# A decoder layer on one core: attention steps spaced wider, and compression's first layer with its operands exchanged

## The diff under test

First layer of compression: the weights of a matmul were a 128x128 tile of w1, and 62 block rows moved (2 x 2 x 16 x 3 = 192 matmuls, for keys and values apart). Now the weights are the block rows of keys and values side by side (2 x 64 columns, two of each 64 zero), and 256 columns of w1 move (16 x 3 for each of keys and values, 96 matmuls). The result then has block rows on partitions, so it is turned by two transposes and a copy before the second layer, and the second layer stands four turned heads later. `b_hi` and `b_lo` are made by one instruction each in place of two. The host lays w1 out anew (`hidden_tiles`).

Attention: transposes follow the scores by two pair steps and values by three, in place of one and two. No ring is made deeper.

```diff
--- before.py
+++ after.py
@@ -129,7 +129,7 @@
         late = m.late()
         onehot = late.take("onehot", [BUCKETS + 1, BIAS_L])
         brow = late.take("brow", [HEADS, BIAS_L])
-        blk = late.take("blk", [P, 2, LP, GROUPS, N_CMP])
+        blk = late.take("blk", [P, LP, 2, DH])
         qf = m.late().take("qf", [P, QT, HEADS, QK])
         w_raw = sb("w_raw", [P, 2, D])
         w_hi = sb("w_hi", [P, 2, D], F32R)
@@ -137,10 +137,11 @@
         cT = sb("cT", [P, 2, S])
 
         pairs = m.mla_values().take("pairs", [P, 2, GROUPS, S])
-        b_hi = sb("b_hi", [P, 2, LP, GROUPS, N_CMP], F32R)
-        b_lo = sb("b_lo", [P, 2, LP, GROUPS, N_CMP], F32R)
+        b_hi = sb("b_hi", [P, LP, 2, DH], F32R)
+        b_lo = sb("b_lo", [P, LP, 2, DH], F32R)
         w2 = sb("w2", [P, 2, HT, DH])
-        hid = sb("hid", [P, 2, HT, GROUPS * N_CMP])
+        hid_rows = sb("hid_rows", [P, CMP_HID])
+        hid = sb("hid", [P, HT, 2, DH])
         posT = sb("posT", [P, LP])
         g1 = sb("g1", [P, KD])
         qkvg = sb("qkvg", [P, 3])
@@ -158,7 +159,6 @@
         trig = sb("trig", [P, 2, QT, HALF])
         kpart = sb("kpart", [P, 4, QT, HALF])
         krot = sb("krot", [P, QT, ROPE])
-        spare = sb("spare", [P, 256])
 
         x_in = [sem(f"x_in{t}") for t in range(QT)]
         w_in = [sem("w_in0"), sem("w_in1")]
@@ -173,6 +173,7 @@
             sem("blk_ok"), sem("bhi_ok"), sem("blo_ok"), sem("hid_ok"), sem("cmp_mm"), sem("cmp_ok"))
         lat_sq, lat_var, lat_std, lat_rs, lat_ok, latT_mm, latT_ok = (
             sem("lat_sq"), sem("lat_var"), sem("lat_std"), sem("lat_rs"), sem("lat_ok"), sem("latT_mm"), sem("latT_ok"))
+        hidT_mm, hidT_ok = sem("hidT_mm"), sem("hidT_ok")
         b_mm, b_row = sem("b_mm"), sem("b_row")
         b_out, b_rep, b_tile, pair_ok = m.b_out, m.b_rep, m.b_tile, m.pair_ok
         neg_ok, eye_ok, ones_ok = sem("neg_ok"), sem("eye_ok"), sem("ones_ok")
@@ -304,7 +305,7 @@
 
                                 act.wait_ge(lat_sq, c * QT + t)
                             act.wait_ge(rows_a, t + 1)
-                            act.activation(spare[:, 0:hi - lo], m.rows[:, t, lo:hi], ACT.Square,
+                            act.activation(hid_rows[:, 0:hi - lo], m.rows[:, t, lo:hi], ACT.Square,
                                            accum_out=stat[:, 4, t:t + 1] if c == 0 else m.lsum[:, t:t + 1]
                                            ).then_inc(lat_sq, 1)
                 if j == 2:
@@ -319,16 +320,14 @@
                     act.wait_ge(rows_v, QT)
                     act.activation(m.gate[:, :, :], m.rows[:, :, R_G:ROW_W], ACT.Exp, scale=-1.0).then_inc(gate_e, 1)
                 if j == 6:
-                    for c in range(2):
-                        act.wait_ge(blk_ok, GROUPS * (c + 1))
-                        act.activation(b_hi[:, c].rearrange("p l g n -> p (l g n)"),
-                                       blk[:, c].rearrange("p l g n -> p (l g n)"), ACT.Copy).then_inc(bhi_ok, 1)
+                    act.wait_ge(blk_ok, 2 * GROUPS + 1)
+                    act.activation(b_hi[:, :, :, :], blk[:, :, :, :], ACT.Copy).then_inc(bhi_ok, 1)
 
             for c in range(3):
                 act.wait_ge(latT_mm, c + 1)
                 act.activation(m.latT[:, c, :], psum[:, c, :], ACT.Copy, scale=qkvg[:, c:c + 1]).then_inc(latT_ok, 1)
 
-            act.wait_ge(blo_ok, 2)
+            act.wait_ge(blo_ok, 1)
             act.wait_ge(b_out, 16)
             for t in range(QT):
                 act.wait_ge(up_mm, t + 1)
@@ -341,8 +340,8 @@
             for c in range(2):
 
                 act.wait_ge(tile_mm, H0 + 4 * (c + 1))
-                act.activation(hid[:, c, :, :], psum[:, 6 + c, 0:HT * GROUPS * N_CMP].rearrange(
-                    "p (h n) -> p h n", h=HT), ACT.Gelu).then_inc(hid_ok, 1)
+                act.activation(hid_rows[c * DH:(c + 1) * DH, :], psum[c * DH:(c + 1) * DH, 6 + c, 0:CMP_HID],
+                               ACT.Gelu).then_inc(hid_ok, 1)
             for u in range(0, 2 * HEADS, 2):
                 act.wait_ge(qkT_mm, u + 1)
                 act.activation(turned(u), psum[0:QK, u % UP_BANKS, :], ACT.Copy).then_inc(qkT_a, 1)
@@ -449,12 +448,13 @@
             def blocks():
 
                 dve.wait_ge(pair_ok, 128)
+                dve.memset(blk[:, :, :, GROUPS * N_CMP:DH], 0.0).then_inc(blk_ok, 1)
                 for c in range(2):
                     for g in range(GROUPS):
                         raw = pairs[:, c, g, :]
                         raw = bass.AP(tensor=raw.tensor, offset=raw.offset,
                                       ap=[raw.ap[0], [2, LP], [CMP_STRIDE, N_CMP]])
-                        dve.tensor_tensor(blk[:, c, :, g, :], raw, posT[:, :].unsqueeze(2).to_broadcast([P, LP, N_CMP]),
+                        dve.tensor_tensor(blk[:, :, c, g * N_CMP:(g + 1) * N_CMP], raw, posT[:, :].unsqueeze(2).to_broadcast([P, LP, N_CMP]),
                                           ALU.add).then_inc(blk_ok, 1)
 
             for j in range(N_COLS):
@@ -486,12 +486,9 @@
                 if j == 5:
                     blocks()
                 if j == 6:
-                    for c in range(2):
-                        dve.wait_ge(bhi_ok, c + 1)
-                        dve.tensor_tensor(b_lo[:, c].rearrange("p l g n -> p (l g n)"),
-                                          blk[:, c].rearrange("p l g n -> p (l g n)"),
-                                          b_hi[:, c].rearrange("p l g n -> p (l g n)").bitcast(F32), ALU.subtract
-                                          ).then_inc(blo_ok, 1)
+                    dve.wait_ge(bhi_ok, 1)
+                    dve.tensor_tensor(b_lo[:, :, :, :], blk[:, :, :, :], b_hi[:, :, :, :].bitcast(F32), ALU.subtract
+                                      ).then_inc(blo_ok, 1)
 
             dve.wait_ge(latT_mm, 3)
             for t in range(QT):
@@ -510,12 +507,15 @@
             for u in range(1, HEADS, 2):
                 dve.wait_ge(qkT_mm, u + 1)
                 dve.tensor_copy(turned(u), psum[0:QK, u % UP_BANKS, :]).then_inc(qkT_v, 1)
-            dve.wait_ge(cmp_mm, 1)
-            dve.tensor_copy(m.kcT[0:DH, :], psum[0:DH, 6, 0:N_CMP]).then_inc(cmp_ok, 1)
-            dve.tensor_copy(m.kcT[DH:P, :], psum[DH:P, 6, 0:N_CMP]).then_inc(cmp_ok, 1)
-            dve.wait_ge(cmp_mm, 2)
-            dve.tensor_copy(m.vc[:, :], psum[0:N_CMP, 7, 0:GROUPS * DH]).then_inc(cmp_ok, 1)
+            dve.wait_ge(hidT_mm, 1)
+            dve.tensor_copy(hid[:, :, :, :].rearrange("p h c n -> p (h c n)"), psum[:, 6, 0:HT * P]).then_inc(hidT_ok, 1)
             for u in range(HEADS + 1, 2 * HEADS, 2):
+                if u == HEADS + 5:
+                    dve.wait_ge(cmp_mm, 1)
+                    dve.tensor_copy(m.kcT[0:DH, :], psum[0:DH, 7, 0:N_CMP]).then_inc(cmp_ok, 1)
+                    dve.tensor_copy(m.kcT[DH:P, :], psum[DH:P, 7, 0:N_CMP]).then_inc(cmp_ok, 1)
+                    dve.wait_ge(cmp_mm, 2)
+                    dve.tensor_copy(m.vc[:, :], psum[0:N_CMP, 6, 0:GROUPS * DH]).then_inc(cmp_ok, 1)
                 dve.wait_ge(qkT_mm, u + 1)
                 dve.tensor_copy(turned(u), psum[0:QK, u % UP_BANKS, :]).then_inc(qkT_v, 1)
 
@@ -598,14 +598,14 @@
 
                 for half in range(2):
                     i = H0 + 2 * t + half
-                    c, h = t // 2, t % 2
+                    c = t // 2
                     pe.wait_ge(wlo_ok, i + 1)
-                    pe.wait_ge(blo_ok, c + 1)
-                    for n in range(KD):
-                        l = half * KD + n
-                        for o, (w, x) in enumerate(((w_hi, b_hi), (w_hi, b_lo), (w_lo, b_hi))):
-                            mm = pe.matmul(psum[:, 6 + c, h * GROUPS * N_CMP:(h + 1) * GROUPS * N_CMP],
-                                           w[:, i % 2, n * P:(n + 1) * P], x[:, c, l, :, :].rearrange("p g n -> p (g n)"),
+                    pe.wait_ge(blo_ok, 1)
+                    for n in range(4):
+                        l = 8 * (t % 2) + 4 * half + n
+                        for o, (x, w) in enumerate(((b_hi, w_hi), (b_lo, w_hi), (b_hi, w_lo))):
+                            mm = pe.matmul(psum[:, 6 + c, 0:CMP_HID], x[:, l].rearrange("p c n -> p (c n)"),
+                                           w[:, i % 2, n * CMP_HID:(n + 1) * CMP_HID],
                                            start=(l == 0 and o == 0), stop=(l == LP - 1 and o == 2))
                     mm.then_inc(tile_mm, 1)
             pe.wait_ge(upq_ok, 2 * QT)
@@ -623,20 +623,26 @@
 
             for u in range(HEADS):
                 turn(u)
+            pe.wait_ge(hid_ok, 2)
+            for h in range(HT):
+                mm = pe.transpose(psum[:, 6, h * P:(h + 1) * P], hid_rows[:, h * P:(h + 1) * P], m.eye[:, :])
+            mm.then_inc(hidT_mm, 1)
+            pe.wait_ge(q_rot, 2 * QT)
+            for u in range(HEADS, HEADS + 4):
+                turn(u)
             pe.wait_ge(w2_in, 16)
-            pe.wait_ge(hid_ok, 2)
```

(27 more changed lines are left out.)

## What the kernel has to compute

```python
def compress(raw, w1, w2):                       # 31 blocks of 32 tokens, stride 16, for 2 groups
    blk = raw[:, cidx] + cmp_pos[None, None, :, None, :]
    blk = jnp.moveaxis(blk, 3, 2).reshape(B, n_cmp, G, CMP_LEN * dh)        # 62 rows of 2048
    return jax.nn.gelu(blk @ w1, approximate=False) @ w2                    # 2048 -> 256 -> 64
k_cmp = compress(kc, cmp_k_w1, cmp_k_w2)
v_cmp = compress(vc, cmp_v_w1, cmp_v_w2)
...
s_c = einsum(q, k_cmp) * scale + bias_c          # o_c, o_s, o_w: compressed, selected, window
p_c = softmax(where(ok_c, s_c, NEG)) * any(ok_c)
out = g0 * (p_c @ v_cmp) + g1 * (p_s @ v_s) + g2 * (p_w @ v_w)
...
s = (q_nope @ k_nope + q_rope @ k_rope) * scale  # the other group (MLA), 8 heads
o_mla = softmax(causal(s)) @ v
```

## The kernel as it stood

| | before |
|---|---|
| median of 3 runs | 1766.95 us (1765.1 to 1774.46) |
| profiled execution | 1772.81 us, span 1771.1 us |
| TensorE matmuls busy | 1683.0 us, 95%, 8969 instructions |
| VectorE busy | 1295.6 us, 73% |
| ScalarE busy | 635.1 us, 36% |
| GpSimd busy | 335.6 us, 19% |
| granted TensorE clock, mean | 0.97 |

### Its profile

One profiled execution on the slowest core, in us unless ns is written; L12 is line 12 of the kernel. 1 busy time (PEld: TensorE's weight loads), 2 busy tenths in 40 slices (PEclk: granted clock), 3 DMA queues, 4 the chain that ended last, 5 costly groups with the idle time before them and its releaser, 6 DMA issues. The chain is left out here.

```text
span 1771.1 us, 25669 instructions
## 1 busy us (share of the span) xinstructions
PE 1683.0 (95%) x8969; PEld 1355.4 (77%) x8969; DVE 1295.6 (73%) x3305; ACT 635.1 (36%) x1006; POOL 335.6 (19%) x305
## 2 busy tenths in 40 slices
PE   7999898988999999999979999998999998999997
PEld 5877576777885556666979999997888887888885
DVE  2445666644558698796887777886888887888887
ACT  3333454533221112222434444664333333333333
POOL 0100011111001054434112221001322222222220
PEclk9997898989999999999989999999999999999999
DMA  6521000032316499989768886445999998999995
GB/s 228 192 98 48 2 1 1 1 110 96 95 48 214 139 322 367 321 305 332 242 210 273 273 281 210 132 128 203 332 320 322 317 327 310 311 319 322 319 325 207
DMA packets 198271, 380.78 MB, mean 215 GB/s; under 512 B 16243, under 2 KB 130739, under 8 KB 197532
## 3 DMA queue, kind: packets, MB, share of 16 engines
q1 hardware_dynamic: 158832, 226.39, 38.8%
q0 software_dynamic: 37952, 143.18, 23.0%
q10 hardware_dynamic: 1388, 9.98, 1.4%
HBM read 340.66 MB, written 41.98 MB: 216 GB/s over the span
## 5 line engine op out<-in xcount | busy, mean ns | idle before, releaser
L1894 PE MATMUL psum<-v_hi,wa_hi 128*128 128x512 f32 x768 | 301.7, 393 | 13.4 <-DVE wa_lo L1844 13.4
L1894 PE MATMUL psum<-v_lo,wa_hi 128*128 128x512 f32 x768 | 300.9, 392 | 0.0
L1894 PE MATMUL psum<-v_hi,wa_lo 128*128 128x512 f32 x768 | 300.8, 392 | 0.0
L1803 ACT ACTIVATE v_hi<-v_raw 128x1024 fp32r<-128x1024 f32 x126 | 133.7, 1061 | 330.5 <-PE psum L1894 262.3
L1430 POOL DMA_INDIRECT u_rows<-u,eid x128 | 167.9, 1312 | 368.4 <-DVE sdot L1569 325.4
L1783 POOL DMA_INDIRECT v_rows<-v,eid x128 | 132.3, 1034 | 534.4 <-DVE x_back L1855 377.5
L103 PE MATMUL psum<-h_hi,u_hi 128*128 128x384 f32 x576 | 200.2, 348 | 13.0 <-DVE u_lo L1578 13.0
L103 PE MATMUL psum<-h_hi,u_lo 128*128 128x384 f32 x576 | 195.5, 339 | 0.0
L103 PE MATMUL psum<-h_lo,u_hi 128*128 128x384 f32 x576 | 195.3, 339 | 0.0
L1840 DVE TENSOR_TENSOR v_lo<-v_raw,v_hi 128x1024 fp32r<-128x1024 f32 x126 | 154.4, 1225 | 43.8 <-ACT v_hi L1803 42.2
L1894 PEld LDWEIGHTS psum<-v_hi,wa_hi 128*128 128x128 f32 x768 | 145.6, 190 | 45.2 <-DVE wa_lo L1844 9.5
(11 more groups left out here) (296 smaller groups left out, 2843.2 us busy)
## 6 DMA issues: line engine op xcount, KB each, us to landing
v_raw<-v SPq DMA_DIRECT2D x126, 512.0 KB, 5.3
u_raw<-uT SPq DMA_DIRECT2D x66, 512.0 KB
v_first<-uT SPq DMA_DIRECT2D x62, 512.0 KB
acts<-act_out SPq DMA_DIRECT2D x128, 192.0 KB
acts_in<-acts SPq DMA_DIRECT2D x128, 192.0 KB
wq_raw<-wq SPq DMA_DIRECT2D x16, 512.0 KB, 3.6
gates<-dense ACTq DMA_DIRECT2D x4, 2048.0 KB, 12.2
gates<-gates SPq DMA_DIRECT2D x31, 256.0 KB
```

The source lines that it names most:

```text
L1803: act.activation(hi[:, c, :], raw[:, c, :], ACT.Copy).then_inc(vhi_ok, 1)
L1894: mm = pe.matmul(psum[:, 2 * t + b, :], w[:, c, ts], v[:, c, bs], start=(first and n == 0), stop=(last and n == 2), skip_group_check=True)
```

## A guess before measuring

TensorE was taken to bound both stretches. Compression 14 to 15 us less (13 from pieces, about 3 from clock, against 1.5 new work) and attention 6 less: 1767 less about 20.5 gives 1746.5 us, range 1735 to 1759.

## On the chip

Run time went down by 2.4%.

| | before | after |
|---|---|---|
| median | 1770.7 us (4 runs, 1765.1 to 1776.92) | 1728.44 us (4 runs, 1726.46 to 1728.94) |
| span of the profiled execution | 1771.1 us | 1727.0 us |
| TensorE busy | 1683.0 us, 95% | 1649.8 us, 96% |
| all ahead of the first up-projection | 109.8 us | 107.6 us |
| first up-projection to the first scores of attention | 59.6 us | 38.2 us |

The ratio of after to before is 0.9761, 95% interval 0.9739 to 0.9784: faster by 2.4%. The stretches are those of the two profiled executions. The two that the change touches give 21.4 and 20.1 us, and nothing is given back behind them. The 2.2 us ahead of them are no gain of the change: the kernel before with only its attention changed also reached its first up-projection at 107.7 us, and the four runs of the kernel before lie up to 11.8 us apart.

A forecast was written before the change was run, and what follows sets the result against it.

The forecast's parts named there:

- Both mechanisms: Compression: fewer, wider first-layer matmuls, net 14 to 15 us less; attention: transposes two pair steps behind find the scale ready, 6 us less.
- the clock given back in compression: Compression: with half the instructions and four times the columns in each, some lost clock returns, about 3 us.
- the size of attention's stall: Attention: TensorE's idle 1.60 us of 20, waiting for VectorE's scale, is 13 us over 165 us.
- the part of it written off to a new wait: Attention: with four-deep rings an exponential waits for a transpose just issued; only 6 us of the 13 counted on.
- the saving should reach the end: Behind attention: everything is dense on TensorE, so the whole saving, about 20.5 us, should reach the kernel's end.
- pieces of 24 us in all that become 11: Compression's first layer: four pieces of about 24 us become 2.8 us each, 11 us in all, 13 us less.
- 1.5 us of new work: Compression: one large high/low split in place of two overlapped, two transposes and one copy cost about 1.5 us.
- The strongest way to the other side: Attention: four-deep ring makes a longer loop, 0.6 us for 52 pair steps, 31 us, ending near 1777 us; slower 0.04.

## Afterwards

### Why the direction was right and the size half of the truth

The forecast was 20.5 us less, 1746.5 us from 1767; measured were 42.3 us less, 1728.44 us from 1770.7, a ratio of 0.9761 (0.9739 to 0.9784). Both mechanisms were right. Three terms of the sum were mis-sized: the clock given back in compression, the size of attention's stall, and the part of it written off to a new wait.

**The main cause.** TensorE bounds both stretches, and the change takes two losses from it. In compression's first layer, 192 matmuls of 62 columns are replaced by 96 of 256 columns, and with the thin matmuls goes a fallen clock: 21.4 us from the first up-projection to attention (59.6 to 38.2 us). In attention the transposes no longer wait for a diagonal matrix that VectorE writes late: 20.1 us (194.8 to 174.7 us). Each part alone gave the kernel 21.2 and 19.8 us. Behind attention nothing changed (1406.9 and 1406.4 us), so the step "the saving should reach the end" was right.

**Compression, forecast 14.5 us less, measured 21.4.** Call a piece the compression's matmuls between two up-projections; there are four. The prediction had three terms. The first was pieces of 24 us in all that become 11, 13 us less: they went from 25.5 to 13.1 us, 12.4 less, so this term was right, though a piece after takes 3.3 us and not 2.8. The second, "about 3 us" of clock given back beside that, is the one that failed: the up-projections around the pieces, unchanged themselves, went from 22.1 to 15.7 us (6.5 less), and the turned heads behind them gave 2.7 us of clock, 9.2 us together. The prediction had looked at one slow up-projection of three and did not count the turned heads at all. The third, 1.5 us of new work, was about 0.2: the two new transposes, with no wait of TensorE that was not there before.

That this is the clock, and that the thin matmuls brought it down, is shown by one run. With 192 matmuls as before but 128 columns moving in each, the stretch fell from 59.6 to 47.9 us, 11.7 us, and the whole kernel by 11.9 us. The number of matmuls and weight loads was unchanged, and so was their spacing at the full clock, 0.11 us; the granted clock of the four rounds went from 0.81 to 1.00. The rows of before contained this size: the clock was 0.81 over 47.4 us and 0.77 over the 12.0 us of turned heads behind, so 0.19 x 47.4 + 0.23 x 12.0 = 11.8 us. Of the 11.7 us some 2.5 lie inside the pieces. Halving the count of matmuls at the full clock gave the other 9.7 us (47.9 to 38.2).

The thin matmuls look paced by their weight loads: the loads were busy 6.65 of 6.90 us in one piece, and moving 128 columns in place of 62 did not change the spacing. No run made the loads themselves shorter, so this is argued and not shown.

**Attention, forecast 6 us less, measured 20.** Two steps failed. First, the size of the loss was read from idle time, 1.60 us of 20, as 13 us. A matmul's recorded time has a tail that overlaps its successor when they run back to back (0.28 us recorded, one start each 0.11 us), and a gap first swallows the tail. A wait labelled 0.47 us belonged to a round that lost 1.11 us (6.61 to 5.50 us for two pair steps of the selected and window branches). The same 1312 or 1313 matmuls count as busy for 172.4 us before and 162.3 us after, so half of the 20 us was in the busy column. The granted clock of attention rose with the change, from 0.93 to 0.95, but this is no large part: with the compression alone changed it was 0.95 too, and attention was only 1.9 us shorter.

Second, half of the gain was written off, because with rings of four units an exponential would wait for a transpose just issued. That wait came, 53.1 us on ScalarE, but it cost TensorE nothing. ScalarE was busy 89 of 175 us and had waited for VectorE's maximum before (57.4 us in the largest such row, 11.5 after); one wait took the place of another on an engine with time to spare. TensorE was busy 20.00 of 20.00 us from 270 to 290 us after the change. Its own new waits, for the copies of turned probabilities, are 3.6 us in all, where the compressed branch comes in. The MLA rounds gained little (about 6.5 us to between 6.2 and 6.4 us). That their longer scores had already hidden the wait fits this, but no run isolates it.

**What the wait was made of.** In VectorE's program the diagonal matrix of a pair's second unit stood behind the bias and maximum of the next pair, which itself waits for TensorE's next scores. In one round VectorE idled 1.34 us for them, 1.05 us of it with the factor's input ready. With the old lags and only that order changed, attention took 172.3 us and the kernel was 19.7 us faster, as much as the wider lags gave. So it was not a lack of time for exponential and factor, but the order in one engine's queue. The wider lags cure it by asking later. Both together were not tried.

**The strongest way to the other side**, a longer loop through the four-deep rings that ends near 1777 us, did not come with this change. (Its price, 0.6 us a pair step, was read from no row, and 1767 - 14.5 + 31 is 1783.5 us; 1777 also keeps the 6 us of attention.) A loop through a ring does bind when one lag outgrows it. With values moved one step further and transposes left where they were, the copies waited 67.4 us on VectorE for values to free their slots, attention took 221.3 us and the kernel 25 us more (one timed run). With four slots of turned probabilities, the copies of one pair then need the values that stand behind them in the same pair step. The change keeps values one step behind the transposes. Whether deeper rings would give more was not tried.

The Trainium skill, TensorE: Matmul & The Clock Gate, section "What's actually happening", says that the clock has two levels and follows how busy the engine has been recently. These runs agree on the levels (0.50 from 120.30 to 125.40 us before, 1.00 in all four rounds after). Busy time as the profile counts it does not tell them apart: TensorE was busy 47.40 of 47.40 us while the granted clock was 0.81, and 38.20 of 38.20 us at 1.00 when the same matmuls moved 128 columns.

### What to carry to other kernels

Where TensorE is never idle, thin matmuls run and the clock column is under 1.00, take (1 - clock) x length over the whole stretch, unchanged operations included, as an estimate of what wider moving operands can give back (11.8 us here, 11.7 measured); and exchange the operands if the small side moves. In a stretch with waits, as attention here, the clock column alone is no such measure. Size a stall by the starts of the instructions around it, not by idle time or its label. A new wait costs only if the engine that waits is the limit, or hands it on to that engine. Before spacing a software pipeline wider, look at what stands ahead of the late result in its producer's queue; and when spacing it, check the ring between each two stages, not the total depth.

### What the runs showed of the hardware that was not expected

- Back-to-back matmuls on split operands with 128-column weights start every 0.11 us with 62 and with 128 columns moving, and every 0.12 us with 256, all at the full clock: up to 128 columns there the moving side was free, and at 256 nearly.
- TensorE's clock fell in a stretch without any idle time: 0.81 over four rounds with 62-column matmuls, 1.00 with 128 or 256 columns. The starts of the 62-column matmuls went from 0.11 to 0.21 us apart at 118.6 us, and the slow level then outlasted them into the up-projection (0.50 from 120.30 to 125.40 us; 5.41 us in place of 2.75).
- The first 15.6 us of attention had a granted clock of 0.61 to 0.67 in the four traces with the old lags and waits between the matmuls, and of 0.78 in the two with the new lags, whichever compression stood in front; in all of them it was 1.00 just ahead.
